# The expert dots of 32 more tokens from gathered rows on VectorE, and dense u products over 352 tokens instead of 384

## The edit

The last 32 of the dense tokens no longer go through the dense u products. Their 32 x 128 pairs are put as 128 rows of 32 pairs each, their u rows are gathered in 32 transfers, and VectorE makes 32 dots per layer, 20 of them in routing and 12 in spreading. GELU of a dot times its gate takes the place of the gate before it is spread, so that the spread gates of these tokens are their weights. All dense u products run over 352 columns instead of 384; the v products stay as they were. The tile with these tokens is searched first, and the first five gathers of far rows move from routing to the end of spreading. In routing the low part of each fourth chunk of u is made by an accumulating transfer.

```diff
@@ constants
+ADDED = 3
+MID = TB
+TDU = TD - MID
+MID_DOTS = PAIRS * MID // P
+TILES = (3, 0, 1, 2)
+DENSE = (3, 1, 2)
...
@@ class HiddenAhead
-        self.hid = sb(ctx, f"ahead{first}_hid", [P, EC, TD])
+        self.hid = sb(ctx, f"ahead{first}_hid", [P, EC, TDU])
...
-            mm = matmul_split(self.nc, self.bank[4 + c][:, 0:TD], (self.uh[:, c, k, :], self.ul[:, c, k, :]),
-                              (xh[:, k, FAR:], xl[:, k, FAR:]), k == 0, k == KT - 1)
+            mm = matmul_split(self.nc, self.bank[4 + c][:, 0:TDU], (self.uh[:, c, k, :], self.ul[:, c, k, :]),
+                              (xh[:, k, FAR:FAR + TDU], xl[:, k, FAR:FAR + TDU]), k == 0, k == KT - 1)
...
+    def negate(self, act, n):
+        self.nc.scalar.activation(self.ul[:, ADDED], self.ur[:, ADDED], ACT.Copy, scale=-1.0).then_inc(self.negated, 1)
+
+    def low_by_transfer(self, pool, n):
+        pool.wait_ge(self.negated, n + 1)
+        pool.dma_start(self.ul[:, ADDED], self.a["peer_u"][self.layer, NG_FULL + self.first + n, :, ADDED],
+                       accum_op=ALU.add).then_inc(self.added, 16)
+        self.nc.gpsimd.engine_nop().then_inc(self.u_low, 1)
...
@@ new class
+class Mid:
+    def __init__(self, nc, a, layer, sb, sem, ctx, far):
+        self.nc, self.a, self.far, self.base = nc, a, far, layer * N_EXPERTS
+        self.index = sb(ctx, "mid_index", [P, MID_DOTS], U32)
+        self.gate = sb(ctx, "mid_gate", [P, MID_DOTS])
+        self.dots = sb(ctx, "mid_dots", [P, MID_DOTS])
+        self.x = far.rows[:, RING - 1, :]
+        self.indexed = sem("md_indexed")
+        self.saved = sem("md_saved")
+        self.x_in = sem("md_x_in")
+        self.loaded = sem("md_loaded")
+        self.landed = [sem(f"md_landed{b}") for b in range(RING - 1)]
+        self.used = sem("md_used")
+        self.acted = sem("md_acted")
+        self.weighed = sem("md_weighed")
+        self.stored = sem("md_stored")
+        self.turned = sem("md_turned")
+        self.kept = sem("md_kept")
+    def parts(self):
+        return [(slice(MID * s, MID * s + MID), slice(MID_DOTS * s, MID_DOTS * s + MID_DOTS)) for s in range(P // MID)]
+    def save_pairs(self, pool, index, gate):
+        pool.wait_ge(self.indexed, 1)
+        pool.dma_start(self.a["mid_index"], index[P - MID:, :]).then_inc(self.saved, 16)
+        pool.dma_start(self.a["mid_gate"], gate[P - MID:, :]).then_inc(self.saved, 16)
+        for rows, _ in self.parts():
+            pool.dma_start(self.x[rows, :], self.a["x_mid"][P - MID:, DT - 1, :]).then_inc(self.x_in, 16)
+    def load_pairs(self, pool):
+        pool.wait_ge(self.saved, 32)
+        for rows, pairs in self.parts():
+            pool.dma_start(self.index[rows, :], self.a["mid_index"][:, pairs]).then_inc(self.loaded, 16)
+            pool.dma_start(self.gate[rows, :], self.a["mid_gate"][:, pairs]).then_inc(self.loaded, 16)
+    def gather(self, pool, j):
+        b = j % (RING - 1)
+        if j == 0:
+            pool.wait_ge(self.loaded, 32 * (P // MID))
+        if j >= RING - 1:
+            pool.wait_ge(self.used, j - RING + 2)
+        pool.indirect_dma_start(self.far.rows[:, b, :], None, self.far.tables[0],
+                                bass.IndirectOffsetOnAxis(ap=self.index[:, j:j + 1], axis=0)).then_inc(self.landed[b], 16)
+    def dot(self, dve, j):
+        b = j % (RING - 1)
+        if j == 0:
+            dve.wait_ge(self.x_in, 16 * (P // MID))
+        dve.wait_ge(self.landed[b], 16 * (j // (RING - 1)) + 16)
+        row = self.far.rows[:, b, :]
+        self.nc.vector.tensor_tensor_reduce(out=row, in0=row, in1=self.x, scale=1.0, scalar=0.0, op0=ALU.mult, op1=ALU.add,
+                                            accum_out=self.dots[:, j:j + 1]).then_inc(self.used, 1)
+    def activate(self, act):
+        act.wait_ge(self.used, MID_DOTS)
+        self.nc.scalar.activation(self.dots[:], self.dots[:], ACT.Gelu_apprx_tanh).then_inc(self.acted, 1)
+    def weigh(self, dve):
+        dve.wait_ge(self.acted, 1)
+        dve.wait_ge(self.loaded, 32 * (P // MID))
+        self.nc.vector.tensor_tensor(self.dots[:], self.dots[:], self.gate[:], ALU.mult).then_inc(self.weighed, 1)
+    def turn(self, pool, gateT):
+        pool.wait_ge(self.weighed, 1)
+        for rows, pairs in self.parts():
+            pool.dma_start(self.a["mid_weight"][:, pairs], self.dots[rows, :]).then_inc(self.stored, 16)
+        pool.wait_ge(self.stored, 16 * (P // MID))
+        pool.dma_start(gateT[:, TDU:], self.a["mid_weight"].rearrange("i p -> p i"),
+                       allow_slow_non_contiguous=True).then_inc(self.turned, 16)
+    def keep(self, act, gateT, gate_part):
+        act.wait_ge(self.turned, 16)
+        self.nc.scalar.activation(gate_part[:, TDU:, :], gateT[:, TDU:].unsqueeze(2).to_broadcast([P, MID, 2]), ACT.Copy).then_inc(self.kept, 1)
...
@@ route_stage
-        SCORE_AT = {6: 1, 16: 2, 26: 3}
-        EXP_AT = {11: 0, 21: 1, 31: 2, 41: 3}
-        TURN_AT = {24: 1, 34: 2, 44: 3}
-        GATHER_AT = 18
+        SCORE_AT = {6: 1, 16: 2, 28: 3}
+        EXP_AT = {12: 0, 22: 1, 34: 2, 45: 3}
+        TURN_AT = {17: 0, 38: 1}
+        SAVE_AT, LOAD_AT = 17, 18
+        GATHER_AT = {19: 0, 27: 4, 32: 8, 39: 12, 44: 16}
...
@@ route_stage, GpSimd
-                    if chunk == GATHER_AT:
-                        for m in range(RING):
-                            far.gather(pool, m)
-                    ahead.low_in_pieces(pool, chunk // EC, chunk % EC)
+                    if chunk == SAVE_AT:
+                        mid.save_pairs(pool, mid_pairs, mid_gates)
+                    if chunk == LOAD_AT:
+                        mid.load_pairs(pool)
+                    if chunk in GATHER_AT:
+                        for j in range(RING - 1):
+                            mid.gather(pool, GATHER_AT[chunk] + j)
+                    if chunk % EC == ADDED:
+                        ahead.low_by_transfer(pool, chunk // EC)
+                    else:
+                        ahead.low_in_pieces(pool, chunk // EC, chunk % EC)
...
@@ route_stage, TensorE: the last transposes stand behind the last product
                 ahead.multiply_for_next(pe, 0)
+                turn(len(DENSE) - 1)
...
@@ route_stage, VectorE
-                for t in range(NT):
+                for i, t in enumerate(TILES):
...
+                    if i >= 2:
+                        mid_dots(8 * (i - 2) + 4)
...
+                    if i in (1, 2):
+                        mid_dots(8 * (i - 1))
+                mid_dots(16)
...
@@ spread_stage
+        ROUTE_DOTS = 20
+        DOT_AT, WEIGH_AT, KEEP_AT = 1, 14, 18
...
+            @block.gpsimd
+            def _(pool):
+                for j in range(ROUTE_DOTS, MID_DOTS):
+                    mid.gather(pool, j)
+                mid.turn(pool, head.gateT)
+                for m in range(RING):
+                    far.gather(pool, m)
...
@@ spread_stage, VectorE
                     if n == 2:
-                        head.split_gates(dve, P, TD, 3)
+                        head.split_gates(dve, P, TDU, 3)
+                    if DOT_AT <= n < DOT_AT + MID_DOTS - ROUTE_DOTS:
+                        mid.dot(dve, ROUTE_DOTS + n - DOT_AT)
+                    if n == WEIGH_AT:
+                        mid.weigh(dve)
+                    if n == STEPS - 3:
+                        dve.wait_ge(mid.kept, 1)
+                        head.split_gates(dve, TDU, TD, 6)
...
@@ spread_stage, ScalarE
+                    if n == WEIGH_AT:
+                        mid.activate(act)
+                    if n == KEEP_AT:
+                        mid.keep(act, head.gateT, head.gate_part)
...
@@ experts_stage
-                            mm = matmul_split(nc, bank[made_in(n, c)][:, 0:TD], (uh[:, c, k, :], ul[:, c, k, :]),
-                                              (xh[:, k, FAR:], xl[:, k, FAR:]), k == 0, k == KT - 1)
+                            mm = matmul_split(nc, bank[made_in(n, c)][:, 0:TDU], (uh[:, c, k, :], ul[:, c, k, :]),
+                                              (xh[:, k, FAR:FAR + TDU], xl[:, k, FAR:FAR + TDU]), k == 0, k == KT - 1)
...
+                        A(wh[:, b, :, TDU:], G[:, NTB - 1], ACT.Copy).then_inc(mid_high, 1)
...
+                        V.tensor_tensor(wl[:, n % 2, :, TDU:], G[:, NTB - 1], as_f32(wh[:, n % 2, :, TDU:]), ALU.subtract)
...
-                load_v(0, 1)
                 for signal, value in gates_stored:
                     sp.wait_ge(signal, value)
                 load_gates(0)
+                load_v(0, 1)
```

More of the change, by code:

```diff
@@ L937, in build_program @@
                     gate_part = sb(ffn, "gate_part", [P, TD, 2], BF16)
+                    mid = Mid(nc, a, layer, sb, peer, ffn, far)
                     with ExitStack() as until_projected:
@@ L956, in build_program @@
                                     first_u("sp", NG_FULL + AHEAD_ROUTE), ident, iota_row, rowT, listed, gateT, gate_part, far,
```

(78 more changed lines are left out.)

12 lines of the change are left out of this document (6 added, 6 removed).

## What the kernel has to compute

```python
def peer_ffn(x, wq, keys, u_tab, v_tab):
    ...
    v1, i1 = lax.top_k(s1, PEER_TOPK)
    v2, i2 = lax.top_k(s2, PEER_TOPK)
    ...
    top_s, pos = lax.top_k(cand, PEER_TOPK)
    eidx = jnp.take_along_axis(cidx, pos, axis=-1)
    gate = jax.nn.softmax(top_s, axis=-1).astype(x.dtype)
    def blk(args):
        xb, eb, gb = args
        hidden = jax.nn.gelu(jnp.einsum('td,thkd->thk', xb, u_tab[eb]))
        return jnp.einsum('thk,thkd->td', gb * hidden, v_tab[eb])
    ...
```

## The kernel as it stood

| what | before |
|---|---|
| time, median of three | 3723.91 us |
| profiled execution, its own time and its span | 3729.97 us, 3728.3 us |
| TensorE busy | 3671.1 us (98%) |
| VectorE busy | 2765.3 us (74%) |
| ScalarE busy | 1489.8 us (40%) |
| GpSimd busy | 1101.9 us (30%) |
| 950 to 1050 us (spreading, layer 1): TensorE, VectorE, DMA share | 99.09 us, 95.26 us, 0.77 and 0.86 |
| 1200 to 1400 us (experts, layer 1): TensorE, VectorE, DMA share | 200.00 us, 172.05 us, 0.97 |

### Profiler output for the unedited kernel

One profiled execution on the slowest core, in us unless ns is written; L12 is line 12 of the kernel. 1 busy time (PEld: TensorE's weight loads), 2 busy tenths in 40 slices (PEclk: granted clock), 3 DMA queues, 4 the chain that ended last, 5 costly groups with the idle time before them and its releaser, 6 DMA issues. The chain is left out here.

```text
span 3728.3 us, 54120 instructions
## 1 busy us (share of the span) xinstructions
PE 3671.1 (98%) x20266; PEld 3254.1 (87%) x20266; DVE 2765.3 (74%) x4663; ACT 1489.8 (40%) x2178; POOL 1101.9 (30%) x934
## 2 busy tenths in 40 slices
PE   9999999999999999999999999999999999999999
PEld 7878888899998999878888787888999989998887
DVE  5256635698889888898863566357979798888997
ACT  3254522344763333233322545223447633333332
POOL 1000000287005555554100000002870065555541
PEclk9999999999999999999999999999999999999999
DMA  4312524254789999999832225242547899999996
GB/s 159 117 61 73 172 85 153 85 196 163 223 273 377 360 361 339 360 397 390 309 131 96 74 69 173 76 153 104 184 163 239 277 380 366 355 346 355 409 388 239
DMA packets 323831, 860.22 MB, mean 231 GB/s; under 512 B 21056, under 2 KB 119360, under 8 KB 298432
## 3 DMA queue, kind: packets, MB, share of 16 engines
q1 hardware_dynamic: 249920, 589.39, 44.4%
q0 software_dynamic: 73728, 268.47, 18.9%
HBM read 763.41 MB, written 94.37 MB: 230 GB/s over the span
## 5 line engine op out<-in xcount | busy, mean ns | idle before, releaser
L97 PE MATMUL bank<-xT_low,u_high 128*128 128x384 f32 (+1 forms) x2144 | 729.2, 340 | 11.6 <-ACT hid L2140 4.3
L99 PE MATMUL bank<-xT_high,u_low 128*128 128x384 f32 (+1 forms) x2144 | 723.0, 337 | 0.0
L98 PE MATMUL bank<-xT_high,u_high 128*128 128x384 f32 (+1 forms) x2144 | 722.6, 337 | 0.0
L1321 POOL TENSOR_TENSOR u_low<-merged,u_high 128x256 fp32r<-128x256 f32 x376 | 321.5, 891 | 1035.5 <-DVE u_low L1297 966.5
L97 PE MATMUL bank<-v_low,w_high 128*128 128x512 f32 x1536 | 598.5, 390 | 3.2 <-DVE v_low L2240 3.0
L99 PE MATMUL bank<-v_high,w_low 128*128 128x512 f32 x1536 | 598.1, 389 | 0.0
L98 PE MATMUL bank<-v_high,w_high 128*128 128x512 f32 x1536 | 598.1, 389 | 0.0
L1372 POOL DMA_INDIRECT far_rows<-peer_u_rows_dram,far_index x256 | 373.1, 1457 | 656.8 <-DVE far_dots L1378 607.7
L1372 POOL DMA_INDIRECT far_rows<-peer_v_dram,far_index x256 | 388.3, 1517 | 340.0 <-DVE x_far L1396 290.6
L2152 ACT ACTIVATE v_high<-v_raw 128x1024 fp32r<-128x1024 f32 x256 | 257.1, 1052 | 456.8 <-PE bank L99 397.0
L97 PEld LDWEIGHTS bank<-xT_low,u_high 128*128 128x128 f32 x2144 | 403.2, 188 | 20.2 <-ACT hid L2140 4.6
(11 more groups left out here) (471 smaller groups left out, 6766.6 us busy)
## 6 DMA issues: line engine op xcount, KB each, us to landing
merged<-peer_u_dram SPq DMA_DIRECT2D x128, 1024.0 KB, 7.9
v_raw<-peer_v_dram SPq DMA_DIRECT2D x128, 1024.0 KB, 9.0
gates_scratch<-stage SPq DMA_DIRECT2D x24, 2048.0 KB, 8.7
G<-gates_scratch SPq DMA_DIRECT2D x64, 768.0 KB, 8.4
hidden_scratch<-ahead_hid SPq DMA_DIRECT2D x72, 384.0 KB, 3.2
hid<-hidden_scratch SPq DMA_DIRECT2D x36, 768.0 KB, 8.5
mg_raw<-w_merge_dram SPq DMA_DIRECT2D x28, 768.0 KB, 4.1
merged<-w_in_dram SPq DMA_DIRECT2D x20, 1024.0 KB, 6.6
```

Of the source, the lines that this page charges most:

```text
L97: nc.tensor.matmul(out, lh, rl, start=first, stop=False)
L98: nc.tensor.matmul(out, lh, rh, start=False, stop=False)
L99: return nc.tensor.matmul(out, ll, rh, start=False, stop=last)
L1321: ins = pool.tensor_tensor(self.ul[:, c, k:k + 2], self.ur[:, c, k:k + 2], as_f32(self.uh[:, c, k:k + 2]), ALU.subtract)
```

## Forecast, written ahead of the run

TensorE, busy 98% of the span, was taken to bound the kernel. Per layer 11 us (routing) + 6 (spreading) - 13 (experts stage) = 4 us slower, 8 us for both layers: 3732 us, range 3692 to 3765 us.

## On the chip

The kernel now needs 1.6% more time.

The changed kernel takes 3782.1 us, median of four runs (3780.6 to 3787.5), against 3725.1 us before: 57 us or 1.55% slower, ratio 1.0155 with a 95% interval of 1.0142 to 1.0167. The forecast was 3732 us.

A forecast was written before the change was run, and what follows sets the result against it.

The forecast's parts named there:

- 11 us lost per layer in routing: Routing: 20 dots (24.4 us) and about 2.5 us of copies overrun VectorE's 11.4 us by 15 us; 11 us later taken.
- 6 in spreading: Spreading: VectorE waits only 8 us over 24 steps, 12 dots take 14.6 us; the stage ends about 6 us later per layer.
- 13 gained in the experts stage: Experts stage: narrower products give up to 18 us per layer; 13 us taken, as DMA engines are already 97% busy.
- VectorE's overrun: Routing: dots and copies exceed VectorE's spare 11.4 us by 15 us; other waits may absorb some, so 11 us.
- The saving of the narrower products: Dense u products: 0.33 us per chunk, 42 us per layer: 16 in routing, 8 in spreading, 18 in the experts stage.
- DMA engines at 97%: Experts stage: gathers of far rows must move the same bytes in less time, so 13 of up to 18 us.

## Review

### Why the prediction was wrong

The prediction said 3732 us: 11 us lost per layer in routing and 6 in spreading, 13 gained in the experts stage. Measured are about 31 lost, 8 lost and 12 gained, twice, and 3782 us. Two of the three terms came out near their size. The step that failed is the 11 us for routing, short by 20 us per layer: it let VectorE's overrun alone set the length of the stage and put at nothing what the change gave GpSimd to issue, and what waits for GpSimd.

**The main cause: the low part of u comes late in routing.** To bring the dots their rows, the change gave GpSimd, per layer, 20 gathers in routing, 14 small transfers of indices, gates and x, and 12 accumulating transfers. GpSimd is also the engine that makes the low part of u for every chunk, in order, and TensorE can't multiply a chunk before its low part is there. In the changed kernel TensorE stood idle for 33.9 us in the routing of layer 1 until accumulating transfers had landed, 65.1 us in both layers, against no such wait before. After the longest of these stops, 11.38 us, its granted clock was at the lower level: matmuls 0.29 us apart instead of 0.16 us, and a mean clock of 0.71 in the 20 us around it. Against the narrower products alone, routing of layer 1 is 41 us longer: 32 us of it are idle time of TensorE (40.7 instead of 8.2 us) and 9 us longer busy time for the same products (211.7 instead of 203.2 us), at a mean clock of 0.93 instead of 0.99.

**How much is whose.** The runs form a chain that starts at 3727.7 us, the kernel before as measured beside them. Products over 352 columns and nothing else: 3693.1 us, 35 less. With all else of the change but the 32 dots (gathers, transfers, the new order of the search), and with each batch of gathers issued behind the low part of its chunk: 3735.3 us, 42 more. With the dots: 3756.7 us, 21 more. With the gathers issued ahead, as the change has it: 3782 us, 25 more. On this path the dots, nearly all that the prediction counted outside TensorE, cost 21 us and the rest 67. The sizes hold for this order of steps only, for the costs overlap. With the transfer replaced by pieces that GpSimd makes itself, all else but the dots cost 34 us (3693.1 to 3726.8 us) and the dots 55 (to 3782.2 us), in part because GpSimd's pieces are slower beside them: 168.0 instead of 149.4 us for the 188 pieces of layer 1. And leaving out the 20 dots of routing from the changed kernel itself changed its time by about 1 us. Nor are the 42 us all GpSimd's: by the stages of the profiled executions some 12 of them lie in spreading, and what the new order of the search costs in routing was not measured by itself.

**Either way of being late is enough.** The transfer without the change's gathers or dots lengthened routing by 16 and 9 us over the narrower products; the rest of the change, gathers included, without transfer or dots by 16 and 20 us; both together by 18 us, when the gathers stand behind. With the transfer taken out and the rest kept, the time stayed at 3782.2 us, and TensorE's 33.9 us of waiting for transfers became 29.4 us of waiting for GpSimd's pieces. The reason in the trace: a transfer must wait until ScalarE has copied the high part and the negated chunk, and then took 10 us at the median to land, where GpSimd makes a low part in 2.8 us when undisturbed. The gathers are one reason for the 10 us and not the only one: with none of the change's gathers in the kernel the median was 10.4 us. The Trainium skill, on its page "DMA: Bandwidth & Descriptors", section "Anatomy of one DMA — SWDGE (gpsimd) path", gives 2.0 us plus bytes at 436 GB/s for a transfer issued by GpSimd, which would be an estimated 3.2 us for these 512 KB; the trace does not agree for these transfers, which add to what they find, with 5.6 us as the shortest and 10 us as the median, and the measurement decides. The same page of the Trainium skill, section "Two DMAs through the same engine are not ordered", states that the pieces of work of one queue start in order; the trace agrees for the three transfers that stood behind four gathers, which landed after 9.9 to 10.6 us, and after 5.7 to 6.0 us once the gathers were issued behind them.

**The saving of the narrower products was named too large.** The prediction put it at 0.33 us per chunk, 42 us per layer, from matmuls 0.160 us apart; that distance is what was measured (six in 0.97 us). Its sum used only 13 us of it, so this did not move the forecast. But with the narrower products alone the kernel gained 35 us for both layers, not 84: routing gave 8.5 and 6.3 of 16 us per layer and spreading 4 of 8. In spreading VectorE had 0.35 us of waiting per step before, and no step can shrink by more than that while VectorE's work stays; the step went from 6.92 us to 6.84 and 6.68 us by turns, about half of the slack. In routing VectorE had 11.4 us before its last piece of work, which also lies below the 16. Why only a part of the slack came back is not shown.

**Spreading was right in size, in part by luck.** 6 us per layer were forecast from 12 dots against VectorE's slack, and 8 us were measured. The reason holds for the dots: a step with a dot took 7.62 us without a wait, where a step took 6.92 us before. But the sum is another one: the narrower products took 4 us off the stage (165 to 161 us), the rest of the change without the dots added 6 (to 167 us), and the dots 6 (to 173 us). The trace of the kernel without the dots (gathers issued behind) shows the middle 6 us in three steps of layer 1, of 8.83, 8.52 and 8.89 us, in which VectorE waits 2.19 us for a high part by ScalarE, 1.90 us for TensorE and 2.21 us for ScalarE's GELU of the dots.

**The experts stage was right in size.** 13 us per layer were forecast and 12 came between the first and the last v product. The reason given, DMA engines at 97%, is not shown: no wait of TensorE there names a transfer, the largest, 4.7 us in layer 1, is for hidden values by ScalarE, and the narrower products alone gain as much there (11 to 12 us).

### What to carry to other kernels

Price a moved piece of work by everything that has to bring it its data, on the engine that issues this and at the place in that engine's program where it will stand; here the dots cost 21 us and all that came with them 67 us, counted in one order of the steps, and 55 and 34 us in a kernel without the accumulating transfer. An engine that is 30% busy over the span may still feed the bottleneck chunk by chunk: look at who waits for it in that stage, not at its share. Before a bottleneck engine's work is cut, read the slack of the engine behind it in each stage, for that is the most that the cut can give; here spreading gave back half of it.

### What the runs showed of the hardware

In the kernel with the narrower products and the accumulating transfer alone, the 24 transfers of 512 KB fall into two groups. Fourteen landed 10.0 to 11.5 us after their issue; a load of u of 1024 KB on SyncE's queue had gone out 1.1 to 1.3 us ahead of each. Eight landed after 5.6 to 6.3 us; the last such load had gone out at least 2.4 us ahead, or had landed. The other two stood behind five gathers and took 12.0 and 11.0 us. No run moved the loads, so that they are the reason is not shown. With the dots of routing left out of the changed kernel, a transfer behind gathers took up to 14.4 us.

The same dot of 1024 columns on VectorE took 1.75 us while GpSimd was making low parts, and 1.22 us while it was not. Timeline of VectorE in the changed kernel:

```profile
838.83 1.75 DVE L1521 CUSTOM_DVE_ANT_0 far_rows<-far_rows 128x1024 f32<-128x1024 f32 x1
...
867.42 1.22 DVE L1521 CUSTOM_DVE_ANT_0 far_rows<-far_rows 128x1024 f32<-128x1024 f32 x1
```

GpSimd in the same trace made twelve pieces from 831.84 us on, in 12.41 us, and in the second stretch was between pieces, issuing transfers. Over both layers, the 16 dots that ran beside pieces took 1.62 to 1.76 us, and the 48 others 1.22 to 1.25 us; most pieces beside dots took 1.72 us, where the shortest pieces take 0.71 us.
